# Where ScalarE's joint table of logarithm and exponent is loaded in the mixer

### Which function is being tuned?

```python
def conv_centred(u, w, bias):            # "si" steps
    ...
    return jax.nn.silu(y + bias)
dt = jax.nn.softplus(dtr + dt_bias)      # "R" steps
a = dt * A                               # A = -exp(a_log)
decay_in = jnp.exp(segsum(a))            # "hx" steps
q, k = rms_norm(q, qn), rms_norm(k, kn)  # "b" steps
p = jax.nn.softmax(s, axis=-1)           # "ex" steps
y = (y + d_skip * xs) * jax.nn.silu(z)   # "zs" step
y = rms_norm(y, gnorm)                   # "sq", "ro", "hi" steps
h = h + gate * (concat([oa, ob, y]) @ w_out)
```

### What was edited?

The two loads by hand in the mixer go. Instead a flag is set at each silu step ("si", "zs"), and the first step behind it that uses logarithm or exponent ("b", "hx", "ex", "ro", "R" but R.3) has the load of the joint set in front of it, ahead of its own waits. The flag is evaluated while the program is built. The loads ahead of the layer norms stay.

```diff
--- before.py
+++ after.py
@@ -608,7 +608,13 @@
                 base, nt = mix_base(layer), out_tokens(layer)
                 act.wait_ge(spilled, 16 * (layer + 1))
                 act.wait_ge(h_lo_s, 8 * (3 * layer + 2))
+                silu_held = False
                 for kind, j in steps(layer):
+                    if kind in ("si", "zs"):
+                        silu_held = True
+                    elif silu_held and (kind in ("b", "hx", "ex", "ro") or kind == "R" and j < 3):
+                        table_ln_exp()
+                        silu_held = False
                     if kind == "E":
                         evacuate(layer, j)
                     elif kind == "S":
@@ -617,8 +623,6 @@
                         decay_rows(layer, j)
                     elif kind == "si":
                         conv_silu(layer, j)
-                        if j == 5:
-                            table_ln_exp()
                     elif kind == "t":
                         token_major(layer, j)
                     elif kind == "b":
```

### What does the profiler show before the change?

The page is one execution under the profiler, slowest core; times in us unless marked ns, Lnnn a source line. Parts: engine busy times, 40 slices in busy tenths (PEclk is TensorE's granted clock), DMA queues, the critical chain, the costliest instruction groups (busy, mean ns, idle before and its releaser), DMA issues.

```text
span 1925.8 us, 25366 instructions
## 1 busy us (share of the span) xinstructions
PE 1762.3 (92%) x9004; PEld 1444.1 (75%) x9004; DVE 1434.1 (74%) x2341; ACT 734.0 (38%) x1072; POOL 49.7 (3%) x97
## 2 busy tenths in 40 slices
PE   0699999998898898999999979999999799879999
PEld 0488888876676466788888858888887578569999
DVE  6888787887778666877777666878786778756766
ACT  3422222226646656222222262222223764654342
POOL 0000000000000000000000000000000000000000
PEclk9999999998999898999999989999999899889999
DMA  8544444422212013544444323444430321125453
GB/s 321 196 175 160 167 150 176 141 79 110 99 44 110 1 75 136 207 151 166 161 154 171 115 85 131 174 152 164 163 142 34 125 97 63 73 110 172 177 174 109
DMA packets 36859, 260.44 MB, mean 135 GB/s; under 512 B 4288, under 2 KB 5632, under 8 KB 6080
## 3 DMA queue, kind: packets, MB, share of 16 engines
q1 hardware_dynamic: 25920, 183.34, 26.4%
q0 software_dynamic: 10880, 76.32, 11.0%
HBM read 253.62 MB, written 5.24 MB: 134 GB/s over the span
## 4 chain that ended last, share of the span: by engine, by line
PE 79%; DVE 8%; ACT 8%; issue 2%; DMA 2%; POOL 0%; DVEq 0%; ACTq 0%; SPq 0%; POOLq 0%
PE ps L1304 24%; PE ps L1305 24%; PE ps L1306 24%; DVE mod_prod L856 3%; ACT n_t L543 2%; PE ps L1370 1%; ACT h_hi L546 1%; PE ps L1577 1%; DMA mod_raw<-mod_in 1%; DVE x_res L937 1%; ACT w_hi L501 1%; DVE w_lo L833 1%; PE ps L1542 1%; ACT w_hi L508 1%; DVE w_lo L838 1%
## 5 line engine op out<-in xcount | busy, mean ns | idle before, releaser
L1304 PE MATMUL ps<-h_hi,w_hi 128*128 128x512 f32 (+1 forms) x1872 | 691.8, 370 | 75.7 <-DVE h_lo L908 66.2
L1305 PE MATMUL ps<-h_lo,w_hi 128*128 128x512 f32 (+1 forms) x1872 | 686.0, 366 | 0.0
L1306 PE MATMUL ps<-h_hi,w_lo 128*128 128x512 f32 (+1 forms) x1872 | 685.3, 366 | 0.0
L1304 PEld LDWEIGHTS ps<-h_hi,w_hi 128*128 128x128 f32 x1872 | 357.6, 191 | 148.7 <-issue 71.9
L1306 PEld LDWEIGHTS ps<-h_hi,w_lo 128*128 128x128 f32 x1872 | 357.3, 191 | 58.4
L1305 PEld LDWEIGHTS ps<-h_lo,w_hi 128*128 128x128 f32 x1872 | 357.8, 191 | 56.4 <-issue 0.2
L937 DVE SCALAR_TENSOR_TENSOR x_res<-ps,abg,x_res 128x256 f32<-128x256 f32 x640 | 272.1, 478 | 155.7 <-PE ps L1306 154.9
L833 DVE TENSOR_TENSOR w_lo<-raw,w_hi 128x2048 fp32r<-128x2048 f32 x132 | 302.0, 2288 | 87.6 <-ACT w_hi L501 87.5
L501 ACT ACTIVATE w_hi<-raw 128x2048 fp32r<-128x2048 f32 x132 | 252.3, 1912 | 270.1 <-PE ps L1306 259.2
L856 DVE CUSTOM_DVE_ANT_0 mod_prod<-mod_raw,cb 128x1024 f32<-128x1024 f32 x288 | 338.7, 1220 | 15.3 <-DMA mod_raw<-mod_in 13.6
L1304 PE MATMUL ps<-a_hi,w_hi 128*128 128x512 f32 (+1 forms) x640 | 232.3, 363 | 2.2 <-DVE x_res L937 2.2
(11 more groups left out here) (189 smaller groups left out, 1322.3 us busy)
## 6 DMA issues: line engine op xcount, KB each, us to landing
raw<-ffn_in SPq DMA_DIRECT2D x132, 1024.0 KB, 4.8
mod_raw<-mod_in POOLq DMA_DIRECT2D x72, 1024.0 KB, 5.1
raw<-proj_in SPq DMA_DIRECT2D x20, 1024.0 KB, 4.9
raw<-out_w_in SPq DMA_DIRECT2D x8, 1024.0 KB, 6.5
x_spill<-x_res SPq DMA_DIRECT2D x2, 2048.0 KB, 7.2
x_res<-x_spill SPq DMA_DIRECT2D x2, 2048.0 KB, 8.1
cb<-c_in SPq DMA_DIRECT2D x2, 1024.0 KB, 4.7
x_res<-x_in SPq DMA_DIRECT2D x1, 2048.0 KB, 11.9
```

The lines of the kernel that those rows point to most:

```text
L1304: pe.matmul(dst, w_hi[:, slot, wsl], hi, start=first, stop=False)
L1305: pe.matmul(dst, w_hi[:, slot, wsl], lo, start=False, stop=False)
L1306: return pe.matmul(dst, w_lo[:, slot, wsl], hi, start=False, stop=last)
```

### What were the times without the change?

| what | before |
|---|---|
| median of 3 runs | 1928.98 us |
| the profiled execution, time / span | 1927.45 / 1925.8 us |
| TensorE busy / VectorE / ScalarE | 92% / 74% / 38% |
| chain of waits: PE / DVE / ACT | 79% / 8% / 8% |
| table loads in all | 30, mean 1283 ns |
| of them by hand (L492) | 10, 12.8 us |
| for silu of the convolution (L722) | 6, 7.7 us |
| for the decay rows (L767, L772) | 2 and 2, 2.6 us each |
| for the first root (L712, L714) | 2 and 2, 2.6 us each |
| for the gate's silu (L637) | 2, 2.6 us |
| for silu elsewhere (L552, L653, L811) | 3, 1 and 1 |
| matmul of the chain at 488.68 to 494.98 us / behind it | 0.43 / 0.23 us |

### Did it help?

Run time stayed within half a per cent, down by 0.48%.

The kernel after takes 1919.91 us (median of 6 runs, 1917.76 to 1921.11) against 1928.89 us (6 runs, 1927.88 to 1929.55): ratio 0.9952, 95% interval 0.994 to 0.9965, so 9.0 us or 0.47% faster. On another occasion the same two kernels gave 1920.42 us (4 runs) and 1928.96 us (13 runs), ratio 0.9954 (0.9938 to 0.9971), 8.5 us. That is beyond the low end of the forecast, 1922.3 us.

What follows compares the result with a forecast made beforehand. No engine is full in the mixers; matmuls wait in turn for ScalarE, VectorE and transfers. Four loads of 1.28 us give 5.1 us at most, less about 0.8 leaves 4.3 us: 1924.7 us, range 1922.3 to 1927.4.

Steps and rivals of the forecast that it cites:

- Which loads go and which are on the chain: Mixers: two loads per layer go; on the chain are layer 0's decay rows, first root, gate and layer 1's first root.
- layer 1's decay rows and gate: Layer 1: chain passes decay rows on VectorE, gate's load only changes places with a copy; both give nothing.
- Four times 1.28 us: Three places in layer 0 and the load at 1554.33 in layer 1, 1.28 us each, 5.1 us at most.
- I take off about 0.8 us: Deduction from the 5.1 us sum because waits ending just behind take some up; leaves 4.3 us.
- The clock was taken as a danger only: Shorter waits shift where TensorE falls to half clock; named the strongest way to the slower side, ending at 1934.8 us.
- the row of the slow matmuls: Layer 0, rows 1: matmuls take 0.43 instead of 0.23 us; such a stretch of 6.3 us costs 2.9 us.
- two new ones: Two new half-clock stretches, 2.9 us each, with nothing saved: 1934.8 us; slower overall was given 0.04.

### Why was the prediction wrong?

The forecast was 1924.7 us, 4.3 us faster; measured were 9.0 us, and 8.5 us on another occasion. The main cause of the measured outcome has two parts: 5.3 us of table loads left the chain of waits, and on top of it TensorE, waiting less, kept its full clock of 2.4 GHz in matmuls that ran at 1.2 GHz before. The second is shown for 1.6 us in layer 1. In layer 0 another 1.3 to 2.9 us came from a higher clock behind the first of the shortened waits, but that the shorter wait caused it is not shown. The number that shows it in layer 1: behind TensorE's wait for the last convolution operand in layer 1, which fell from 3.16 to 1.88 us, the same work took 8.03 instead of 9.62 us; with the loads all kept and TensorE's wait filled with six unused matmuls, down to 1.77 us, it took 8.01 us.

- **Which loads go and which are on the chain: right.** Four loads less were forecast and four it was. Layer 0's decay rows gave 1.44 us, its first root 1.28 us, its gate about 1.3 us, layer 1's first root 1.3 us; layer 1's decay rows and gate gave nothing, as was said. Four times 1.28 us was said, 5.3 us came.
- **"I take off about 0.8 us": wrong.** Some of the sum was to be taken up by waits ending just behind. None was: after each place the shift stays, for example over the 810 us from layer 0's output through both feed-forwards to layer 1's decay rows, within 0.1 us. In these traces each load that stood on the chain gave its full length. The attention of layer 0 did take time back (see below), but by a lower clock and not by a wait that ended just behind.
- **The clock was taken as a danger only: this is the step that failed.** The prediction had the row of the slow matmuls (0.43 instead of 0.23 us for 6.3 us, a cost of 2.9 us) and used it for the way to the slower side alone, "two new ones", and put the way to the faster side at nothing without a reason. It did not ask what ended the idle time before that very stretch. It was the wait that the change shortens, from 4.34 to 2.90 us. The gain from there was 2.9 us in one execution and 1.3 us in another; the corresponding stretch in layer 1 gave 1.6 us in both. Together 2.9 to 4.5 us were missing from the sum. Only layer 1's part is shown to come from the wait: in layer 0, with the gate's load moved alone and the wait still 4.33 us, 1.3 us came as well, and with the decay rows' load alone the wait was 2.90 us and only 1.3 of the 2.9 us came.
- **The danger was real, but smaller than the 5.8 us reckoned with (two stretches of 2.9 us).** In layer 0's attention 1.0 and 2.5 us were lost, where the clock's mean was 0.88 against 0.89 to 0.90. With it the two traces add up to 9.0 and 6.3 us.
- **The Trainium skill**, "TensorE: Matmul & The Clock Gate", section "HAM oscillation — how this bites in real kernels", describes that waits between bursts of matmuls throttle TensorE so that the next burst starts at the low clock. Layer 1 agrees with that in eight of eight traces: after 3.16 us of waiting the next matmuls were slow in 4 of 4, after 1.77 to 1.88 us in none of 4. The same page of the Trainium skill says in "What's actually happening" that how many matmuls run cold varies from run to run; the gap of 2.9 us in layer 0 agrees, with no slow matmul in one execution of the kernel after and 3.4 us of them in another.

What stays open: by medians the kernel was 2.9 us faster with the decay rows' load saved alone, 6.7 us with the first root's alone, and 2.3 us with the gate's moved alone, 11.9 us in all against 8.5 to 9.0 for the whole. The excess is not shown to be real: the ratios of the same runs (0.9992, 0.9969, 0.9996) give 1.5, 6.0 and 0.8 us, and the intervals of the first and the last include no difference at all. Nor is it settled where the whole's 8.5 to 9.0 us lie beyond the 5.3 us of the loads and the 1.6 us of layer 1's clock: 1.6 to 2.1 us are left, and layer 0's clock gave 2.9 - 1.0 = 1.9 us on balance in one traced execution and took 2.5 - 1.3 = 1.2 us in the other. TensorE's waits in the attention (in the kernel before 1.83 and 2.18 us in layer 0, 4.71, 1.12 and 2.22 us in layer 1) get a different clock behind them in each execution, and in one with the two earlier waits filled this cost 5.3 us in layer 1. What decides it was not found.

### What carries over to other kernels?

When an instruction is taken out of a wait of TensorE, look at the matmuls behind that wait: where they run at half clock, the shorter wait may give back as much again as the instruction's own time, and where they are fast only the instruction's own time is to be had. One trace is not enough to size it, since the same wait had different clocks behind it in different executions. A table load between the logarithm and the exponent of a short root costs its full 1.28 us if TensorE waits for the root's successor, so one load of the joint set ahead of both is to be preferred, best placed ahead of the wait for their input (layer 1: the load at 1544.75 us ends before the input comes). Filling such a gap with unused matmuls raised the clock behind it and still made the kernel slower, 1931.46 against 1929.27 us: judge it by the whole kernel and by several executions, not by the place.

### What did the runs show of the hardware that was not expected?

- At one place, the last convolution operand of layer 1, a wait shorter by 1.3 us decides on half clock: it came behind 3.16 us in 4 of 4 traces and behind 1.77 to 1.88 us in none of 4, and is worth 1.6 us. This is no limit for other places: in layer 0's attention of the kernel before, behind waits of 1.83 and 2.18 us close together, the granted clock was 0.50 from 641.6 to 651.8 us. The same gap of 2.9 us had no slow matmuls, or 3.4 us of them, in two executions of one program; an unchanged gap of 4.07 us had 3.4 us of them in seven traces and 6.8 us in one.
- A switch costs the load's 1283 ns and little more here: in the chain of the kernel before, the exponent starts 1.29 us after the load begins (479.30 and 480.59 us). The little more is an overlap that is lost: without a load between them one ScalarE operation starts about 0.1 us before the last one ends (478.46 us, where the copy ahead runs until 478.56), with a load it waits for that end. The Trainium skill, "ScalarE: Activation LUTs", section "What ACT_TABLE_LOAD costs", gives the same 1283 ns and a drain of about 1380 ns beside it; no such time stands around any of these loads, and removing one saved 1.28 to 1.44 us.
- The runs of one kernel spread by 3 to 5 us here (the kernel before 1926.67 to 1931.43 us over 29 runs, the kernel after 1917.76 to 1921.11 over 6 and 1918.25 to 1923.1 over 4), and by 10 to 13 us with the decay rows' load alone, the gate's load moved alone or the gaps filled. The mean granted clock went from 0.967 to 0.971 in the 29 runs of the kernel before; that of the kernel after was 0.972 in nine of ten runs and 0.970 in one.
